# The final norm moved into the last down-projection, and GpSimd out of the meeting ahead of head pairs

### What does this kernel compute?

```
def rms_norm(x, g):
    xf = x.astype(jnp.float32)
    y = xf * lax.rsqrt(jnp.mean(xf * xf, axis=-1, keepdims=True) + EPS)
    return (y * g.astype(jnp.float32)).astype(x.dtype)
...
def conv_ffn(x, g, w_in, conv_w, conv_b, w_out, past):
    ...
    return (jax.nn.silu(a) * b) @ w_out, up[:, -(CONV_W - 1):]
...
    for layer in range(DEPTH):
        ...
        xp = xp + yp
        xs = xs + ys
        fp, cp = conv_ffn(xp, *f, jnp.zeros((xp.shape[0], CONV_W - 1, 2 * D_FF), xp.dtype))
        fs, cs = conv_ffn(xs, *f, state_ffn_conv[layer])
        xp = xp + fp
        xs = xs + fs
    y_prompt = rms_norm(xp, norm_final)
    y_sample = rms_norm(xs, norm_final)
```

### What does the change do?

The norm's block goes. A new class does its work inside the last group of the second layer: that group's down-projection runs cut by cut, squares and sums of a cut go beside the products of the next, the scalings are shared between VectorE and GpSimd (which takes tiles that ScalarE has multiplied with the gain), and squares get eight buffers of their own per cut. Stores are by half cuts. GpSimd no longer takes part in the meeting ahead of head pairs, so three engines meet instead of four; two engines wait for the last strip load before B instead. GpSimd's wait for the stores of the second layer goes to its end.

```diff
+class Final:
+
+    def __init__(self, mem, gain0, y):
+        self.m, self.gain0, self.y = mem, gain0, y
+        self.squared, self.added, self.summed = mem.sem("final_squared"), mem.sem("final_pairs_added"), mem.sem("final_summed")
+        self.var, self.std, self.inv = mem.sem("final_var"), mem.sem("final_std"), mem.sem("final_inv")
+        self.gained, self.normed_v, self.normed_p = mem.sem("final_gained"), mem.sem("final_normed_v"), mem.sem("final_normed_p")
+        self.stored = mem.sem("final_stored")
+        self.wide = mem.raw[:, :, :].rearrange("p a b -> p (a b)").rearrange("p (a b) -> p a b", a=KT)
+
+    SHARED = {0: 4, 1: 4, 2: 5}
+
+    def square(self, c, k):
+        n = CUTS[c][1] - CUTS[c][0]
+        return self.wide[:, k, 0:n] if c == 1 else self.m.sq[:, k, 0:n]
+
+    def gain(self, k):
+        return self.m.gains[:, self.gain0 + k:self.gain0 + k + 1]
+
+    def scalar(self, e, ffn):
+
+        m = self.m
+        for c, (a, b) in enumerate(CUTS):
+            for k in range(KT):
+                if c and k == 6:
+                    self.root(e, c - 1)
+                ffn.wait_added(e, c, k)
+                if c == 2 and k == 0:
+                    e.wait_ge(self.summed, 4)
+                e.activation(self.square(c, k), m.x[:, k, a:b], ACT.Square).then_inc(self.squared, 1)
+                if k >= self.SHARED[c]:
+                    e.wait_ge(self.squared, KT * c + k + 1)
+                    e.activation(m.x[:, k, a:b], m.x[:, k, a:b], ACT.Copy, scale=self.gain(k)).then_inc(self.gained, 1)
+        self.root(e, 2)
+
+    def root(self, e, c):
+        m, n = self.m, CUTS[c][1] - CUTS[c][0]
+        e.wait_ge(self.var, c + 1)
+        e.activation(m.rms[:, c, 0:n], m.rms[:, c, 0:n], ACT.Sqrt).then_inc(self.std, 1)
+
+    def add_pairs(self, e, c):
+
+        for k in range(0, KT, 2):
+            e.wait_ge(self.squared, KT * c + k + 2)
+            e.tensor_tensor(self.square(c, k), self.square(c, k), self.square(c, k + 1), ALU.add).then_inc(self.added, 1)
+
+    def share(self, e, c):
+
+        m, (a, b) = self.m, CUTS[c]
+        e.wait_ge(self.inv, c + 1)
+        for k in range(self.SHARED[c], KT):
+            e.wait_ge(self.gained, sum(KT - self.SHARED[x] for x in range(c)) + k - self.SHARED[c] + 1)
+            e.tensor_tensor(m.x[:, k, a:b], m.x[:, k, a:b], m.rms[:, c, 0:b - a], ALU.mult).then_inc(self.normed_p, 1)
+
+    def gpsimd(self, e):
+        self.add_pairs(e, 0)
+        self.add_pairs(e, 1)
+        for c in range(3):
+            self.share(e, c)
+
+    def sums(self, e, c):
+
+        m, n = self.m, CUTS[c][1] - CUTS[c][0]
+        for k in range(0, KT, 1 if c == 2 else 2):
+            if c == 2:
+                e.wait_ge(self.squared, KT * c + k + 1)
+            else:
+                e.wait_ge(self.added, 4 * c + k // 2 + 1)
+            e.matmul(m.ps4[c][:, 0:n], m.ones[:, :], self.square(c, k), start=k == 0,
+                     stop=k == KT - (1 if c == 2 else 2)).then_inc(self.summed, 1)
+
+    def variance(self, e, c):
+        m, n = self.m, CUTS[c][1] - CUTS[c][0]
+        e.wait_ge(self.summed, (4, 8, 16)[c])
+        e.tensor_scalar(m.rms[:, c, 0:n], m.ps4[c][:, 0:n], 1.0 / D_MODEL, EPS, ALU.mult, ALU.add).then_inc(self.var, 1)
+
+    def inverse(self, e, c):
+        m, n = self.m, CUTS[c][1] - CUTS[c][0]
+        e.wait_ge(self.std, c + 1)
+        e.reciprocal(m.rms[:, c, 0:n], m.rms[:, c, 0:n]).then_inc(self.inv, 1)
+
+    def scale(self, e, c, k):
+        m, (a, b) = self.m, CUTS[c]
+        e.wait_ge(self.inv, c + 1)
+        e.scalar_tensor_tensor(m.x[:, k, a:b], m.x[:, k, a:b], self.gain(k), m.rms[:, c, 0:b - a],
+                               ALU.mult, ALU.mult).then_inc(self.normed_v, 1)
+
+    def vector(self, e, ffn):
+
+        for c in range(3):
+            for k in range(KT):
+                ffn.ve_add_cut(e, c, k)
+                if c and k == 5:
+                    self.variance(e, c - 1)
+                elif c and k == 6:
+                    self.inverse(e, c - 1)
+                elif c == 2 and k < 4:
+                    e.wait_ge(self.squared, 8)
+                    self.scale(e, 0, k)
+        e.wait_ge(self.squared, 16)
+        self.scale(e, 1, 0)
+        self.scale(e, 1, 1)
+        self.variance(e, 2)
+        self.scale(e, 1, 2)
+        self.scale(e, 1, 3)
+        self.inverse(e, 2)
+        for k in range(self.SHARED[2]):
+            self.scale(e, 2, k)
+
+    def sync(self, e):
+
+        own, shared = 0, 0
+        for c, (a, b) in enumerate(CUTS):
+            e.wait_ge(self.normed_v, own + 4)
+            e.dma_start(self.y[:, 0:4, a:b], self.m.x[:, 0:4, a:b]).then_inc(self.stored, 16)
+            own, shared = own + self.SHARED[c], shared + KT - self.SHARED[c]
+            e.wait_ge(self.normed_v, own)
+            e.wait_ge(self.normed_p, shared)
+            e.dma_start(self.y[:, 4:8, a:b], self.m.x[:, 4:8, a:b]).then_inc(self.stored, 16)
+        e.wait_ge(self.stored, 96)
+
...
     def open(self, e, j):
 
         e.drain().then_inc(self.opened, 1)
-        e.wait_ge(self.opened, j * 4 + 4)
+        e.wait_ge(self.opened, j * 3 + 3)
 
     def wait_all(self, e):
 
...
 
     def gpsimd(self, e, j, more):
         m, kind, io, st = self.m, self.kind, self.io, self.stream
-        self.open(e, j)
         if kind in "AB":
             ok, ov, oks, ovs, k0, s0 = io.stores[kind]
             st.wait_left(e, j + self.p0, len(st.results))
...
-    def tensor(self, e, norm):
+    def tensor(self, e, norm, final=None):
         self.pe_up(e, 0, 0, norm)
         with e.Fori(0, (GROUPS - 1) // 2) as i:
             self.pe_up(e, i, 1)
             self.pe_down(e, i, 0)
             self.pe_up(e, i, 2)
             self.pe_down(e, i, 1)
-        self.pe_down(e, (GROUPS - 1) // 2, 0, last=True)
+        if final:
+            self.pe_down_by_cut(e, final)
+        else:
+            self.pe_down(e, (GROUPS - 1) // 2, 0, last=True)
+
+    def pe_down_by_cut(self, e, final):
+
+        m, i = self.m, (GROUPS - 1) // 2
+        e.wait_ge(self.glow, i * 4 + 2)
+        for c, (a, b) in enumerate(CUTS):
+            for mt in range(KT):
+                n, q = 4 + mt // 4, KT * c + mt
+                if c == 0 and mt % 4 == 0:
+                    e.wait_ge(self.low, i * 12 + n + 1)
+                e.wait_ge(self.banks_free, i * 48 + q + 1)
+                for k in range(2):
+                    col = (mt % 4) * 2 * P + k * P
+                    for x, w, first in ((m.gh, m.wh, True), (m.gl, m.wh, False), (m.gh, m.wl, False)):
+                        mm = e.matmul(m.ps4[4 + q % 4][:, 0:b - a], w[:, n % 3, col:col + P], x[:, k, a:b],
+                                      start=k == 0 and first, stop=k == 1 and w is m.wl)
+                mm.then_inc(self.down, 1)
+                if c and mt == 4:
+                    final.sums(e, c - 1)
+        final.sums(e, 2)
+
+    def ve_add_cut(self, e, c, mt):
+
+        m, i, (a, b) = self.m, (GROUPS - 1) // 2, CUTS[c]
+        q = KT * c + mt
+        e.wait_ge(self.down, i * 48 + q + 1)
+        e.tensor_tensor(m.x[:, mt, a:b], m.ps4[4 + q % 4][:, 0:b - a], m.x[:, mt, a:b], ALU.add).then_inc(self.banks_free, 1)
+
+    def wait_added(self, e, c, mt):
+
+        e.wait_ge(self.banks_free, 4 + (GROUPS - 1) // 2 * 48 + KT * c + mt + 1)
...
-    def scalar(self, e, norm):
+    def scalar(self, e, norm, final=None):
...
         self.sc_ghigh(e, L, 1)
+        if final:
+            final.scalar(e, self)
         e.wait_ge(self.tails_out, 16 * GROUPS)
...
         self.po_glow(e, L, 1)
+        if final:
+            final.gpsimd(e)
...
-        self.ve_add(e, L, 0, 0, 24)
+        if final:
+            final.vector(e, self)
+        else:
+            self.ve_add(e, L, 0, 0, 24)
...
+                final = Final(m, GAIN_FINAL, io.y) if layer else None
...
                     a.pairs(e, a.scalar)
+                    e.wait_ge(a.strip_in, 16 * (PAIRS + 1))
                     b.pairs(e, b.scalar, last=True)
...
                     e.memset(m.products[:, :, 512:513], 1.0)
+                    e.wait_ge(a.strip_in, 16 * (PAIRS + 1))
                     b.pairs(e, b.vector, last=True)
...
-                    e.wait_ge(stored, 128)
                     d.load_strip(e, 0)
                     c.pairs(e, c.gpsimd, last=True)
                     d.pairs(e, d.gpsimd)
                     e.wait_ge(d.strip_in, 32 * (PAIRS + 1))
+                    e.wait_ge(stored, 128)
 
                 @block.scalar
                 def _(e):
...
                     out.vector(e)
         end_phase()
         ffn_layer(1)
-        with ExitStack() as ctx:
-            norm = norm_of_x("norm_final", GAIN_FINAL, dst=lambda k, a, b: m.x[:, k, a:b])
-            m.sq, m.rms = sb(ctx, "sq_final", [P, 4, 384]), sb(ctx, "rms_final", [P, 3, 384])
-            with nc.Block() as block:
-                @block.sync
-                def _(e):
-                    for c, (a, b) in enumerate(CUTS):
```

(33 more changed lines are left out.)

### What did one profiled run look like?

One profiled execution on the slowest core, in us unless ns is written; L12 is line 12 of the kernel. 1 busy time (PEld: TensorE's weight loads), 2 busy tenths in 40 slices (PEclk: granted clock), 3 DMA queues, 4 the chain that ended last, 5 costly groups with the idle time before them and its releaser, 6 DMA issues. The chain is left out here.

```text
span 3162.2 us, 48853 instructions
## 1 busy us (share of the span) xinstructions
PE 2954.5 (93%) x17424; PEld 2587.5 (82%) x17424; DVE 1760.9 (56%) x3218; ACT 864.7 (27%) x1989; POOL 674.6 (21%) x377
## 2 busy tenths in 40 slices
PE   6999999998999999999989898988989999999996
PEld 5877877755999999999988755544579999999995
DVE  4344466753755555555655355656375555555565
ACT  3344444422211111111131143455141111111112
POOL 2111111101333232323231100000043323332230
PEclk8999999999999999999999999999999999999998
DMA  2111111001111111111011100001011111111111
GB/s 95 41 50 55 49 42 37 28 21 53 41 48 43 45 41 48 42 47 41 21 60 34 40 12 6 7 11 27 24 61 48 41 48 41 47 41 48 41 34 57
DMA packets 52800, 127.67 MB, mean 40 GB/s; under 512 B 11760, under 2 KB 19968, under 8 KB 52640
## 3 DMA queue, kind: packets, MB, share of 16 engines
q1 hardware_dynamic: 44160, 108.33, 10.7%
q0 software_dynamic: 5312, 16.80, 1.5%
q10 hardware_dynamic: 3168, 0.18, 0.1%
HBM read 111.52 MB, written 13.76 MB: 40 GB/s over the span
## 5 line engine op out<-in xcount | busy, mean ns | idle before, releaser
L1391 PE MATMUL ps<-hh,wh 128*128 128x384 f32 (+1 forms) x2096 | 690.0, 329 | 15.8 <-DVE hl L183 9.0
L1391 PE MATMUL ps<-hl,wh 128*128 128x384 f32 (+1 forms) x2096 | 688.9, 329 | 0.0
L1391 PE MATMUL ps<-hh,wl 128*128 128x384 f32 (+1 forms) x2096 | 688.3, 328 | 0.0
L1525 POOL TENSOR_TENSOR wl<-raw,wh 128x1024 fp32r<-128x1024 f32 x132 | 382.0, 2894 | 1014.9 <-ACT wh L1459 1014.9
L1391 PEld LDWEIGHTS ps<-hh,wh 128*128 128x128 f32 x2096 | 395.2, 189 | 20.2 <-DVE hl L183 10.9
L1391 PEld LDWEIGHTS ps<-hh,wl 128*128 128x128 f32 x2096 | 395.6, 189 | 0.0
L1391 PEld LDWEIGHTS ps<-hl,wh 128*128 128x128 f32 x2096 | 394.1, 188 | 0.4
L1459 ACT ACTIVATE wh<-raw 128x1024 fp32r<-128x1024 f32 x132 | 138.6, 1050 | 429.2 <-PE pot L1425 295.9
L1469 ACT ACTIVATE tail<-u 128x2 f32<-128x2 f32 x88 | 17.9, 203 | 713.2 <-DVE u L1579 713.2
L1597 DVE SCALAR_TENSOR_TENSOR gates<-u,par,gates 128x1090 f32<-128x1090 f32 x88 | 203.9, 2317 | 3.1
L1612 DVE TENSOR_TENSOR x<-pst,x 128x384 f32<-128x384 f32 (+1 forms) x264 | 139.5, 535 | 92.7 <-PE pst L1425 91.0
(11 more groups left out here) (315 smaller groups left out, 5918.6 us busy)
## 6 DMA issues: line engine op xcount, KB each, us to landing
raw<-in_ffn_w SPq DMA_DIRECT2D x132, 512.0 KB, 3.3
w<-in_w SPq DMA_DIRECT2D x64, 256.0 KB, 2.6
raw_mix<-in_w SPq DMA_DIRECT2D x12, 512.0 KB, 3.5
w<-in_w_out SPq DMA_DIRECT2D x16, 256.0 KB, 2.7
strip<-in_bias POOLq DMA_DIRECT2D x5, 640.0 KB, 4.5
x<-in_x SPq DMA_DIRECT2D x4, 768.0 KB, 9.3
out_y<-x SPq DMA_DIRECT2D x2, 1536.0 KB, 6.5
out_bv<-vt POOLq DMA_DIRECT2D x4, 512.0 KB, 3.0
```

The costliest lines, as they stand in the source:

```text
L1391: mm = e.matmul(bank[:, 0:b - a], w[:, n % 3, k * P:(k + 1) * P], x[:, k, a:b], start=k == 0 and first, stop=k == KT - 1 and w is m.wl)
L1525: e.tensor_tensor(m.wl[:, n % 3, :], m.raw[:, n % 3, :], m.wh[:, n % 3, :].bitcast(F32), ALU.subtract).then_inc(self.low, 1)
```

### How fast was the old version?

| what | value |
|---|---|
| time, median of 3 executions | 3158.12 us (3157.8 to 3163.3) |
| profiled execution, its own time | 3163.8 us |
| profiled execution, span | 3162.2 us |
| granted TensorE clock, mean share of full speed | 0.973 |
| TensorE busy | 2954.5 us (93%) |
| VectorE busy | 1760.9 us (56%) |
| ScalarE busy | 864.7 us (27%) |
| GpSimd busy | 674.6 us (21%) |

### What was predicted before the run?

The end was taken as one serial chain, the final norm after the down-projection, 39.7 us. From 3158.1 us, 18 for the norm and 5 for the meetings were subtracted, giving 3135 us, range 3130 to 3142.

### What happened to the run time?

The edit saved 0.65% of the run time.

The kernel after takes 3141.46 us (median of 4 executions, 3137.72 to 3143.77), the kernel before 3160.71 us (4 executions, 3157.80 to 3164.83): 19.2 us less, ratio 0.9935, 95% interval 0.9923 to 0.9947. The profiled execution of the kernel after took 3142.83 us, its span is 3140.5 us.

What follows compares the result with a forecast made beforehand.

Steps and rivals of the forecast that it cites:

- 18 us from the norm: End of the kernel: norms of cuts 0 and 1 go under the next cut's products, 21.8 us in place of 39.7.
- 5 from the meetings: Meetings ahead of head pairs in A and D: without GpSimd, about 5 us less with the rest.
- sums of squares: Norm's sums on TensorE: 2.7 us each for cuts 0 and 1 within the products, 4.8 us for cut 2 behind them.
- 1 us for a product that waits for a bank: Last down-projection: allowance of 1 us for a product waiting for a bank while VectorE is in a reciprocal.
- Variance and root: Norm of cut 2, behind its sums of squares and before the 2.18 us reciprocal: about 1.0 us.
- Five scalings, 5 x 0.475 = 2.4 with GpSimd doing three beside them: Norm of cut 2, after the reciprocal: VectorE does five instead of eight scalings, 2.4 us, GpSimd three beside them.
- The half cut's store: Last store at the end of the kernel: put at 5 us, by the 6.9 us of the whole one.
- 0.7 us for a meeting in A and 1 us in D: Meetings ahead of head pairs: gain per meeting without GpSimd, three in each stage; some drain and start stay.
- The strongest way to a slower end: Down-projection: VectorE and GpSimd hold its banks, products stretch by over 25 us, time about 3165 us; slower given 0.02.

### Why was the prediction right, and where its terms were off?

**The outcome.** 3135 us with 3130 to 3142 was forecast, 3141.46 measured; 23 us less was forecast, 19.2 measured (16.7 to 24.3 by the interval). The direction and the range hold; the two terms of the sum do not, and that the sum came so close is in part luck, because their errors have opposite signs: 18 us from the norm and 5 from the meetings were forecast, and 9 to 12 and about 9 were measured.

**The main cause.** The kernel gains twice, in two places that have nothing to do with each other. With GpSimd put back into the meeting, and the norm left inside the down-projection, the kernel took 3151.09 us; with the meeting of three alone, and the norm in its own block, it took 3151.24; before, 3160.22 on the same chip. By these medians that is 9.1 us for the norm (95% interval 7.0 to 15.8) and 9.0 us for the meeting (5.7 to 13.0), together 18.1 of the 19.2. For the norm the traces say more: the stretch from the last down-projection to the end took 64.5 us before and 52.6 in both traces that have the norm inside and the table load where the change puts it, 11.9 less.

**The norm: the mechanism was right in the main, its size was not.** As forecast, the norms of the first two cuts go beside the products, and sums of squares cost TensorE 2.58 and 2.88 us among them (2.7 each forecast) and 4.73 at the end (4.8 forecast). But the forecast left only the norm of the last cut behind the last product, which ends at 3120.56, and in the trace VectorE's reciprocal of the second cut (3121.02) and the scalings of that cut come behind it too. Instead of 18 us the norm gave 11.9. Three terms were too small:

- "1 us for a product that waits for a bank" was 1.94 us of waiting and about 1.3 more of half clock. The wait was not only the reciprocal's 2.55 us: ahead of it ScalarE loads the root's table, 1.28 us, which in the serial norm before had also stood on the chain (1.28 us at 3131.66) and which the sum forgot when it moved the root into the middle of the products. Behind the wait the granted clock was 0.59, and two results took 1.70 and 1.61 us. With the table loaded ahead of time the wait was 0.5 us, the clock stayed at 1.00, the same two results took 1.15 and 0.89 us, and the stretch was 49.5 us instead of 52.6. The Trainium skill (ScalarE: Activation LUTs, What ACT_TABLE_LOAD costs) puts the load at 1283 ns; the trace agrees, with 1.28. The same section adds a drain of 1380 ns, and the trace does not show it: the load starts at 3106.97, 0.02 us behind the scaling ahead of it, and the root at 3108.26, 0.01 us behind the load.
- Variance and root were put at 1.0 us between the last sum and the reciprocal and took 3.25 (3125.29 to 3128.54). VectorE's program has four scalings of the cut before there, two ahead of the variance and two behind it, and the first two were not done when the sums were: the variance starts at 3126.13. With GpSimd's scalings left out the same piece took 1.5 us, so the order alone cost about 0.5 us and the rest came with the slower scalings of the next point.
- "Five scalings, 5 x 0.475 = 2.4 with GpSimd doing three beside them" took 4.11. The price was read from the block before, where VectorE scaled alone (3.80 us for eight); beside GpSimd a scaling of the last cut took 0.884 us on average, and 0.549 in a kernel that leaves GpSimd's scalings out (0.995 and 0.653 in the wide cuts). In that kernel the work from the last sum to the last scaling took 6.1 us instead of 9.55, and the stretch was 49.2 us instead of 52.6. The Trainium skill (GPSIMD Engine Reference, Specifications) says that GpSimd's way to the on-chip memory is shared with VectorE, with contention for VectorE's instructions with two inputs there; the trace agrees: scalings, with two such inputs, are slower, and adds with one input in PSUM are not (486 and 485 ns).

The half cut's store, put at 5 us, took 5.7 (3134.84 to 3140.5).

**The meetings: right about the wait, silent on the clock.** 0.7 us for a meeting in A and 1 us in D were forecast; 0.86 and about 0.8 went, in three meetings each, which is the 5 us of the sum. The other 4 go with TensorE's clock, which the sum had left out: in the ten microseconds behind one meeting the granted clock was 0.66 before, 1.00 with the meeting of three alone and 0.50 in the kernel after, and the pairs took 71.3, 67.8 and 71.5 us. With GpSimd in the meeting six pairs took 71.5 us on average and none less than 71.2; without it twelve took 69.4, the three at a clock of 1.00 67.7 or 67.8. It is not shown that the 0.86 us decides this: behind the first meeting, with the same wait in every trace, the clock varied from 0.56 to 0.83.

**A trap avoided.** The waits before also put 13.2 us of TensorE's idle time in C down to GpSimd; the forecast counted nothing for C, though it does not say why. GpSimd had long arrived there: it has no work from 1786 us to 2113.51, and its drain for the next meeting follows the opening of the last, the first at 1804.8. From its first scores to D's, C took 273.3 us before and 273.7 after, and with GpSimd gone those waits stand under VectorE (us, times, longest us; before, then after):

```profile
PE ps L647 <- POOLq L527: 13.2, 3, 6.0
...
PE ps L773 <- DVEq L653: 16.4, 4, 6.0
```

**The strongest way to a slower end**, products stretched by over 25 us, fell far short: the 24 results with the sums of two cuts among them took 32.7 us, 8.7 more than the 24.0 before, 5.5 of them the sums.

### What carries over to other kernels?

When a serial tail is folded under other work, price each piece in its new place: here a table load and a reciprocal, which had cost the tail only their own time, held up TensorE there, and its clock fell behind the wait. Sharing elementwise work with GpSimd can be worth nothing when VectorE reads two on-chip tensors at the same time: five scalings beside GpSimd's three took 4.11 us, all eight on VectorE alone 3.80 in the kernel before. An engine without need of a meeting should leave it, but whether it was last there is read from its own arrival, not from the name that a wait for several semaphores bears.

### What did the runs show of the hardware that was not expected?

- A VectorE scaling with two tensors in the on-chip memory took 995 ns beside GpSimd and 653 on average without it (384 columns), 884 and 549 (322 columns); an add with one input in PSUM stayed at 486.
- In all three traces with a wait of TensorE of 1.94 us in the last cut it was followed by a stretch partly at half clock: a granted clock of 0.59 over 4.2 us in the kernel after, 0.64 over 4.7 us with the meeting undone, 0.66 over 5 us without GpSimd's scalings. After the one wait of 0.5 us at the same place the clock stayed at 1.00.
- Behind the same meeting with the same wait (6.45 us of VectorE's) the granted clock over ten microseconds was 1.00 in one kernel and 0.50 in another, and the pair's time 67.8 or 71.5 us. Part of the scatter of the kernel's time between executions may be made there; with one trace of each kernel that is not shown.
